# Second mixer: key and output transposes moved from TensorE to DMA

### What is the reference?

```python
h = rms_norm(x, norm_w)                       # x: (8, 2048, 1024)
proj = h @ w_in                               # split into the 11 parts that follow
a_q, a_k, a_v, a_gate, b_q, b_k, b_v, b_gate, b_low, m_a, m_b = split(proj)
y_a = (sliding_window_attention(rope(a_q), rope(a_k), a_v) * silu(a_gate)) @ w_a_proj
log_a = log_sigmoid(b_low @ b_gate_up + bias) / 16
# gated linear attention, 4 heads, key width 128, value width 256, per chunk:
#   q_e = q * exp(cumsum(log_a));  k_e = k * exp(-cumsum(log_a))
#   o   = tril(q_e k_e^T) v + q_e @ state;  state = decay * (state + k_e^T v)
o_b = rms_norm(gla(b_q, b_k, b_v, log_a), b_out_norm_w) * silu(b_gate)
y_b = o_b @ w_b_proj
merged = sigmoid(m_a) * y_a + sigmoid(m_b) * y_b
out = rms_norm(x + merged @ w_out, final_norm_w)
```

### What was edited?

The keys' transposes (`kT`) leave TensorE and ScalarE: SyncE issues one DMA transpose of the 128x1024 tile per group, SBUF to SBUF, as soon as KE is written, and it comes first among the group's transfers. The layout of KTOK changes to suit. The outputs' transposes (`obT`) of all groups but the last become one DMA transpose per block, into new SBUF tiles OBT that VectorE reads in place of PSUM; the last group's two blocks stay on TensorE. The residual loads `c_load` of a group's two output blocks move from the group before, where each followed a store, into the group that uses them; the y loads are put between the transposes. The list of semaphore names, which loses p_kT and a_kT and gains dkT, dob0 and dob1, is left out of the diff.

```diff
@@ -158,6 +158,7 @@
         sinkexp = sb("sinkexp", [128, 16], F32)
         small = sb("small", [128, 48], F32)
         neghalf = sb("neghalf", [128, 4], F32)
+        OBT = [sb("obt%d" % i, [128, 8, 128], BF16) for i in range(2)]
         epsb = sb("epsb", [128, 1], F32)
 
 
...
@@ -183,7 +184,7 @@
         VB = [r1b[:, 0, 0:1024], r1b[:, 0, 1024:2048], r1b[:, 1, 0:1024]]
         QE = r1b[:, 1, 1024:2048].rearrange("p (h t) -> p h t", h=4)
         KE = r1b[:, 2, 0:1024].rearrange("p (h t) -> p h t", h=4)
-        KTOK = r1b[:, 2, 1024:2048].rearrange("p (b h d) -> p b h d", b=2, h=4)
+        KTOK = r1b[:, 2, 1024:2048].rearrange("p (h b d) -> p h b d", h=4, b=2)
         C = R2[:, 0:2, :].rearrange("p a (h n) -> p (a h) n", h=2)
         EB = R2[:, 2, :].rearrange("p (h t) -> p h t", h=4)
         WO = RA[:, 0:8192].rearrange("p (u k c) -> p u k c", u=2, k=8)
...
@@ -244,7 +245,7 @@
 
             def claim_tp(freed_by, count):
 
-                if tp_freed[0] is not None and tp_freed[0] != ("v_oT", tp_freed[0][1]) or freed_by in ("a_kT", "a_gk"):
+                if tp_freed[0] is not None and tp_freed[0] != ("v_oT", tp_freed[0][1]) or freed_by == "a_gk":
                     e.wait_ge(s[tp_freed[0][0]], tp_freed[0][1])
                 tp_freed[0] = (freed_by, count)
 
...
@@ -447,13 +448,6 @@
                     m = e.matmul(att4[:, h, :], lhsT=KE[:, h, tok(n % 2)], rhs=QE[:, h, tok(n % 2)], start=True, stop=True)
                 m.then_inc(s["p_att"], 1)
 
-            def kT(g):
-                claim_tp("a_kT", g + 1)
-                for b in range(2):
-                    for h in range(4):
-                        m = e.transpose(out=tp8[:, 4 * b + h, :], in_=KE[:, h, tok(b)], identity=ident[:])
-                m.then_inc(s["p_kT"], 1)
-
             def o(n):
                 e.wait_ge(s["v_atm"], n + 1)
                 if n % 2 == 1:
...
@@ -470,12 +464,12 @@
                 if n == NBLK - 1:
                     return
                 if pair == 0:
-                    e.wait_ge(s["a_kT"], n // 2 + 1)
+                    e.wait_ge(s["dkT"], 16 * (n // 2 + 1))
                 else:
                     e.wait_ge(s["v_inc"], 2 * n + 1)
                 for hh in range(2):
                     h = 2 * pair + hh
-                    m = e.matmul(pk4[:, hh * 256:(hh + 1) * 256], lhsT=KTOK[:, n % 2, h, :],
+                    m = e.matmul(pk4[:, hh * 256:(hh + 1) * 256], lhsT=KTOK[:, h, n % 2, :],
                                  rhs=VB[n % 3][:, h * 256:(h + 1) * 256], start=True, stop=True)
                 m.then_inc(s["p_inc"], 1)
 
...
@@ -577,7 +571,6 @@
                     YA(2 * NG - 2)
                 lb = (g + 1) // 2
                 att(n0)
-                kT(g)
                 GB(2 * g)
                 o(n0)
                 inc(n0, 0)
...
@@ -601,13 +594,15 @@
                     GK(lb, 3)
                 MB(2 * g + 1)
                 inc(n1, 1)
-                obT(n0)
                 if nxt:
                     V(n0 + 2)
                     V(n0 + 3)
+                else:
+                    obT(n0)
                 if g:
                     OUT(n0 - 2)
-                obT(n1)
+                if not nxt:
+                    obT(n1)
                 if g:
                     OUT(n0 - 1)
                 if g % 2 == 0 and g < NG - 2:
...
@@ -799,7 +794,7 @@
                 e.wait_ge(s["a_enb"], g + 1)
                 if g > 0:
                     e.wait_ge(s["p_att"], 2 * g)
-                    e.wait_ge(s["p_kT"], g)
+                    e.wait_ge(s["dkT"], 16 * g)
                 t0 = (g % 2) * 256
                 e.tensor_tensor(out=KE, in0=quad(("KE", g)), in1=C[:, :, t0:t0 + 256], op=ALU.mult).then_inc(s["v_ke"], 1)
 
...
@@ -839,10 +834,13 @@
 
             def obT(n):
                 g, b = n // 2, n % 2
-                e.wait_ge(s["p_ob"], n + 1)
+                if g == NG - 1:
+                    e.wait_ge(s["p_ob"], b + 1)
+                else:
+                    e.wait_ge(s["dob%d" % b], 16 * (g + 1))
                 if b == 0:
                     e.wait_ge(s["v_sgb"], 2 * g + 2)
-                t2 = tp8.rearrange("p (h t) i -> p h t i", t=2)
+                t2 = (tp8 if g == NG - 1 else OBT[b][:]).rearrange("p (h t) i -> p h t i", t=2)
                 o2 = gr(g).rearrange("p (h t) n -> p h t n", t=2)
                 for half in range(2):
                     m = e.scalar_tensor_tensor(out=o2[:, :, half, tok(b)], in0=t2[:, :, half, :], scalar=bnwT[:, half:half + 1],
...
@@ -1136,12 +1134,6 @@
                     e.wait_ge(s["p_inc"], 2 * (n - 2))
                 e.activation(out=VB[n % 3], in_=bank(("V", n))[:], func=AF.Copy).then_inc(s["a_V"], 1)
 
-            def kT(g):
-                e.wait_ge(s["p_kT"], g + 1)
-                if g > 0:
-                    e.wait_ge(s["p_inc"], 4 * g)
-                e.activation(out=KTOK.rearrange("p b h d -> p (b h) d"), in_=tp8, func=AF.Copy).then_inc(s["a_kT"], 1)
-
             def sq_o(n):
                 e.wait_ge(s["p_o"], n + 1)
                 if n > 0:
...
@@ -1498,6 +1489,20 @@
                 e.dma_start(out=hr(g, True).rearrange("p k t -> p (k t)"), in_=hscr[g]
                             ).then_inc(s["dh%d" % ((g + NG) % RING)], 16)
 
+            def kT(g):
+                e.wait_ge(s["v_ke"], g + 1)
+                if g > 0:
+                    e.wait_ge(s["p_inc"], 4 * g)
+                e.dma_start_transpose(out=KTOK.rearrange("p h b d -> p (h b) d"), in_=KE.rearrange("p h t -> p (h t)")
+                                      ).then_inc(s["dkT"], 16)
+
+            def obT(n):
+                b = n % 2
+                e.wait_ge(s["v_ob"], n + 1)
+                if n >= 2:
+                    e.wait_ge(s["v_obT"], n - 1)
+                e.dma_start_transpose(out=OBT[b][:], in_=OB[b]).then_inc(s["dob%d" % b], 16)
+
             def y_store(i):
                 e.wait_ge(s["v_ya"], i + 1)
                 e.dma_start(out=yscr[i], in_=YS[i % 2][:].rearrange("p c t -> p (c t)")).then_inc(s["dys%d" % (i % 2)], 16)
...
@@ -1572,21 +1577,35 @@
                     e.dma_start(out=fnw_bc[:], in_=fnorm_w.partition_broadcast(128)).then_inc(s["dlate"], 16)
             h_reload(3)
             for g in range(NG):
+                last = g == NG - 1
+                kT(g)
+                if g > 1:
+                    c_load(2 * g - 2)
                 if g == 0:
                     y_store(2 * NG - 2)
                     y_load(0)
+                else:
+                    y_load(2 * g)
+                if not last:
+                    obT(2 * g)
+                if g > 1:
+                    c_load(2 * g - 1)
+                if g == 0:
                     y_store(2 * NG - 1)
                     y_load(1)
                 else:
-                    y_load(2 * g)
                     y_load(2 * g + 1)
+                if not last:
+                    obT(2 * g + 1)
                 if g + 4 < NG:
                     h_reload(g + 4)
                 if g:
                     c_store(2 * g - 2)
-                    c_load(2 * g)
+                    if last:
+                        c_load(2 * g)
                     c_store(2 * g - 1)
-                    c_load(2 * g + 1)
+                    if last:
+                        c_load(2 * g + 1)
             c_store(NBLK - 2)
             for j in range(2):
                 cols = slice(512 * j, 512 * j + 512)
```

More of the change, by code:

```diff
@@ L29 @@
 SEM_NAMES = (
-    "dx0 dx1 dx2 dconst dpos0 dpos1 dnw dgup dlate dlow dkv dtab dcs0 dcs1 dsw dswk dhs0 dhs1 dhs2 dhs3 dh0 dh1 dh2 dh3 "
+    "dx0 dx1 dx2 dconst dpos0 dpos1 dnw dgup dlate dlow dkv dtab dcs0 dcs1 dsw dswk dkT dob0 dob1 dhs0 dhs1 dhs2 dhs3 dh0 dh1 dh2 dh3 "
     "dys0 dys1 dyl0 dyl1 dxb0 dxb1 dst0 dst1 "
     "p_hT p_Q p_KV p_GA p_MA p_YA p_sc p_pv p_oT p_LOW p_GK p_QE p_KE p_V p_GB p_MB p_YB p_OUT "
-    "p_att p_kT p_o p_inc p_ob "
+    "p_att p_o p_inc p_ob "
     "v_set v_tab v_var v_h v_rqB v_rqA v_rkB v_kv v_msk v_den v_rec v_on v_sga v_oT v_ya "
     "v_spl v_low v_gup v_scan v_qe v_ke v_atm v_vo v_ob v_sgb v_inc v_obT v_yb v_mrg v_cadd v_vc v_fin "
-    "a_tab a_sinkexp a_sq a_hT a_exp a_tga a_tma a_gk a_ln a_dec a_eb a_enb a_V a_kT a_sqo a_tgb a_tmb a_csq "
+    "a_tab a_sinkexp a_sq a_hT a_exp a_tga a_tma a_gk a_ln a_dec a_eb a_enb a_V a_sqo a_tgb a_tmb a_csq "
     "g_set g_sel g_rs g_T g_K g_rso g_S g_mrg g_rc"
```

### What did one profiled run look like?

One profiled execution on the slowest core, in us unless ns is written; L12 is line 12 of the kernel. 1 busy time (PEld: TensorE's weight loads), 2 busy tenths in 40 slices (PEclk: granted clock), 3 DMA queues, 4 the chain that ended last, 5 costly groups with the idle time before them and its releaser, 6 DMA issues.

```text
span 756.3 us, 16405 instructions; the slowest of 8 cores (750.6 to 756.3 us)
## 1 busy us (share of the span) xinstructions
PE 688.5 (91%) x6320; PEld 548.9 (73%) x6320; DVE 430.9 (57%) x682; ACT 274.3 (36%) x419; POOL 186.3 (25%) x152
## 2 busy tenths in 40 slices
PE   0618799999999999999999999999999999999993
PEld 0516688888888888886987858778587685876961
DVE  5545657676768777663554464454644545554453
ACT  2232343434343434235332453324532236232321
POOL 3024101112111111120141421504215043160420
PEclk9959799999999999999999999999999999999997
DMA  9999922328632223189985014121130120302113
GB/s 198 192 188 237 185 71 78 112 78 172 169 113 78 85 78 112 51 179 177 178 175 103 22 35 126 44 73 54 42 126 16 41 87 15 127 15 70 57 42 139
DMA packets 33194, 78.28 MB, mean 103 GB/s; under 512 B 4475, under 2 KB 7163, under 8 KB 33118
## 3 DMA queue, kind: packets, MB, share of 16 engines
q1 hardware_dynamic: 22142, 55.54, 24.3%
q0 software_dynamic: 10976, 21.69, 18.3%
HBM read 71.91 MB, written 17.56 MB: 118 GB/s over the span
## 4 chain that ended last, share of the span: by engine, by line
PE 81%; DVE 5%; issue 5%; DMA 4%; ACT 3%; POOL 1%; DVEq 0%; SPq 0%; POOLq 0%; ACTq 0%
PE bigB L260 27%; PE bigA L260 27%; PE bigA L270 7%; PE bigB L270 6%; PE ps L311 2%; DMA ws<-w_units 2%; PE pk L323 2%; DMA r<-r 1%; PE tp L334 1%; PE ps L464 1%; PE tp L487 1%; PE pk L478 1%; PE ps L466 1%; DVE r L637 1%; PE tp L278 1%
## 5 line engine op out<-in xcount | busy, mean ns | idle before, releaser
L260 PE MATMUL bigB<-hR,ws 128*128 128x256 bf16 x1568 | 184.7, 277 | 0.1
L260 PE MATMUL bigA<-hR,ws 128*128 128x256 bf16 x1504 | 174.7, 275 | 4.6 <-DMA ws<-w_units 4.6
L260 PEld LDWEIGHTS bigB<-hR,ws 128*128 128x128 bf16 x1568 | 154.3, 100 | 22.8 <-issue 2.4
L260 PEld LDWEIGHTS bigA<-hR,ws 128*128 128x128 bf16 x1504 | 146.8, 99 | 25.6 <-issue 6.5
L1085 ACT ACTIVATE ra<-ps 128x1024 bf16<-128x1024 f32 x60 | 61.3, 1022 | 84.5 <-PE ps L311 84.5
L1319 POOL TENSOR_TENSOR ra<-r 128x1024 bf16<-128x1024 f32 x16 | 37.6, 2349 | 149.4 <-DMA r<-r 149.4
L260 PE MATMUL bigA<-GR,ws 128*128 128x256 bf16 x544 | 62.2, 273 | 2.6 <-DVE r L794 1.0
L260 PEld LDWEIGHTS bigA<-GR,ws 128*128 128x128 bf16 x544 | 52.6, 98 | 9.9 <-issue 3.8
L717 DVE TENSOR_TENSOR ra<-ra,maskF 128x1024 bf16<-128x1024 bf16 x60 | 52.1, 869 | 11.4 <-ACT ra L1085 11.4
L260 PE MATMUL bigB<-GR,ws 128*128 128x256 bf16 x480 | 54.8, 272 | 1.5 <-DVE GR L744 0.8
L260 PEld LDWEIGHTS bigB<-GR,ws 128*128 128x128 bf16 x480 | 46.5, 98 | 7.7 <-issue 2.1
(11 more groups left out here) (170 smaller groups left out, 1035.2 us busy)
## 6 DMA issues: line engine op xcount, KB each, us to landing
ws<-w_units POOLq DMA_DIRECT2D x18, 1024.0 KB, 17.1
x<-x SPq DMA_DIRECT2D x27, 512.0 KB, 4.1
r<-r SPq DMA_DIRECT2D x64, 128.0 KB, 2.3
out<-x SPq DMA_DIRECT2D x15, 512.0 KB, 4.8
hscr<-hR SPq DMA_DIRECT2D x8, 512.0 KB, 2.9
yscr<-ys SPq DMA_DIRECT2D x16, 256.0 KB, 2.6
hR<-hscr SPq DMA_DIRECT2D x8, 512.0 KB, 3.4
ys<-yscr SPq DMA_DIRECT2D x16, 256.0 KB, 2.6
```

Of the source, the lines that this page charges most:

```text
L260: m = e.matmul(p[:, c * 256:(c + 1) * 256], lhsT=w[:, k, c * 128:(c + 1) * 128], rhs=src[:, k, :], start=(k == 0), stop=(k == 7))
```

### How long did it take before?

| | |
|---|---|
| three runs, lowest, median, highest | 755.93, 777.95, 835.64 us |
| profiled execution, its own time | 757.88 us |
| its span, slowest core (all cores) | 756.3 us (750.6 to 756.3) |
| busy: TensorE matmul (PE), VectorE (DVE), ScalarE (ACT), GpSimd (POOL) | 91%, 57%, 36%, 25% of the span |
| chain that ended last, by engine | PE 81%, DVE 5%, issue 5%, DMA 4%, ACT 3% |

### What did the forecast say?

TensorE was taken to bound the second pass; removing key transposes (4.9 us) and output transposes (8.5) saves 13.4 us, with half taken off in part of the groups: 749 us, 8 times in 10 between 741 and 774.

### What happened to the run time?

New time over old: 1.0203, so slower.

The changed kernel takes 771.26 us (770.79 to 771.67, four runs), against 755.93 and 757.00 us for the kernel before: 1.0203 times the time, 95% interval 1.0185 to 1.0220.

A forecast was written before the change was run, and what follows sets the result against it.

The forecast's parts named there:

- TensorE bounds the second pass, so work taken from it comes off the end: Second pass, 440 to 757 us: TensorE busy 301.3 of 317 us, so removed work shortens the kernel nearly one for one.
- A batch of eight transposes costs 8 times 76 ns, in all 13.4 us: TensorE, second pass: 64 key transposes save 4.9 us and 112 output transposes 8.5, at about 76 ns each.
- The saving reaches the end but for half of it in part of the groups: Whole second pass: half of the 13.4 us saving taken off in part of the groups, giving 749 us.
- ceiling: Whole kernel: the most the removed transposes could save, 13.4 us or 1.8%, so over 2% was out of reach.
- The key transpose has 6.9 us and, at the rate of a plain transfer behind an output store, just fits: Each group's start: keys ready at 604.5 us, needed at 611.4; the transpose would land near 609.5 to 611.
- which the prediction counted as harmless: Residual loads moved into the group that uses them: needed only late in their group; no cost given.
- The outputs' transposes have the time of several projections: Output blocks, second pass: their DMA transposes have several projections' time to land; no cost given.
- the sum: Second pass: transposes taken from TensorE, 4.9 us for keys and 8.5 for outputs, together 13.4 us.
- The way to the other side: a transpose of some 10 us in every group, 774 us: Key transpose behind the store: TensorE stands about 4 us in 8 groups, 32 less 13 us; slower by over 2%: 0.23.

### Why was the prediction wrong?

The main cause of the outcome is one group out of eight. In group 0 of the second pass the DMA engines are full of weight loads (90% of their time between 367 and 385 us), and the first key transpose, issued in the middle, lands after 17.6 us in place of 3.1; an output transpose of the same group, issued behind two more weight loads, takes 13.6 in place of 2.8. TensorE stands 11.5 and 7.9 us for them on the core traced, and runs the first projection after each at a lower clock, 6.1 and 5.5 us in place of 3.7. With only that group's transposes put back on TensorE the kernel took 751.96 us, 0.9944 times the kernel before; with only its keys' put back 760.40 us; with all of them on DMA 771.26 us, 1.0203 times. With all on DMA and two of the weight loads held until the key transpose had landed, that transpose landed after 6.3 us and its wait fell from 11.5 to 0.3 us.

- *TensorE bounds the second pass, so work taken from it comes off the end.* Right. In groups 1 to 7, where no transpose is late, the pass is 5.1 us shorter.
- *A batch of eight transposes costs 8 times 76 ns, in all 13.4 us.* Mis-sized. Busy time divided by count includes the pipelined end of the last matmul, which the next instruction overlaps. The price on the engine is from start to start: before, the attention scores of a block start at 607.00, eight transposes at 607.23 and the next projection at 607.67; after, scores at 622.16 and the projection at 622.39. A batch is worth 0.44 us, and 22 of them 9.7, not 13.4. Group 7, which loses only its key batch, is shorter by just that (32.8 to 32.3 us). The two lines from before:

```profile
607.23 0.61 PE L454 MATMUL tp<-ident,r 128*128 128x128 bf16 x8
607.67 3.66 PE L260 MATMUL bigB<-hR,ws 128*128 128x256 bf16 x32
```

- *The saving reaches the end but for half of it in part of the groups.* (The 749 us predicted take off half of the whole saving.) Right in kind: groups 1 to 7 lose 19 batches, 8.4 us, and gain 5.1. TensorE's waits for the scaled queries at a group's end rose from 1.6 to 3.4 us, and 1.0 us for the residual add came new, together 2.8 of the 3.3 us that are missing. That reads as TensorE, with less to do, reaching a chain of VectorE, ScalarE and GpSimd that was already close; no run tested it. About half of the corrected ceiling is what the kernel with group 0's transposes back on TensorE keeps, 4.2 us by its ratio.
- *The key transpose has 6.9 us and, at the rate of a plain transfer behind an output store, just fits.* Right for seven groups, even pessimistic: it landed 3.0 to 3.3 us after its issue, with output stores issued some 2 us ahead of it. It depends on the order of SyncE's queue: with the residual loads put back in front of it, it was issued about 5 us late and the kernel took 785.7 us. The move of these loads, which the prediction counted as harmless, is what lets the transposes fit.
- *The outputs' transposes have the time of several projections.* Too wide, though it did no harm in groups 1 to 6, where they landed after 2.7 to 2.8 us. In group 0 VectorE asked for the late one 3.8 us after its issue, about one projection, and the small steps that TensorE needs stand behind it in VectorE's order.
- **The step that failed** is to have taken the landing time of a plain transfer from 500 to 740 us, where the DMA engines are mostly idle (19% busy with SyncE's queue), for all eight groups. Group 0 lies outside that stretch. There the landing took 17.6 and 13.6 us, and the two waits and the low clock behind them, 23.8 us, are a term that the sum does not have. The profile of before had the warning: the DMA line of its 40 slices stands at 8 to 9 tenths from about 320 to 400 us, and between 355 and 440 us its plain stores of 256 KB took 8.3 us to land (median of three), against 2.6 us for loads of that size later:

```profile
DMA  9999922328632223189985014121130120302113
```

```profile
yscr<-ys SPq DMA_DIRECT2D x3, 256.0 KB, 8.3
```

That price would have told the sign and not the size: the key transpose was issued at 367.4 us and TensorE was ready for it at 373.6, so at 8.3 us it would have waited about 2 us, by estimate, and not 11.5. On TensorE the transposes used no DMA engine.
- *The way to the other side: a transpose of some 10 us in every group, 774 us.* The number came close, the mechanism did not. Transposes are not slow by themselves; two that meet the weight loads are. The measured 771.26 us lies inside the stated 741 to 774 us because of this other mechanism, and that is luck.

The Trainium skill says the rule that was passed over, in "DMA: Bandwidth & Descriptors", section "Issuing engines are not separate DMA queues": transfers issued from different engines run on the same 16 DMA engines and interleave. The trace agrees: GpSimd's loads and SyncE's transposes share them, and holding back two of the loads cut the wait from 11.5 to 0.3 us.

### What carries over to other kernels?

A transfer that replaces work on a compute engine has to be priced in every stage where it runs, with the DMA load and the landing times of that stage; one stage in which the engines are full of prefetches can cost more than all the others save. Where the stages differ, keep the old path for the crowded one: here that turned 2.0% slower into 0.6% faster. Ask, too, which waits stand ahead of the transfer in the queue that issues it. And price short matmuls from start to start, not by busy time.

### What did the runs show of the hardware?

A DMA transpose of 128x1024 bf16 within SBUF landed in 2.7 to 3.3 us in groups 1 to 7, where the DMA engines were not full, nearly as a plain load of 256 KB did (2.6), and held SyncE's queue for 1.22 us at issue, where a plain one held it for 0.3 to 0.5. The profile's page counts 27,707 packets under 512 B in place of 4,475, about 1,056 for each of the 22 transposes.

TensorE's clock went to its lower level over the first wait: in the stretch from 380 to 390 us the granted clock was 0.50, which is 1.2 GHz. TensorE had stood for 11.5 us up to 385.1, and the projection that followed took 6.13 us in place of 3.66.

```profile
380.00:390.00 10.00, 4.92 (x24) 3.50 (x25) 0.77 (x2) 0.00 (x0) 1.04 (x1) 0.50 0.60 127
```

The gate multiply got slower where it reads its input from SBUF in place of PSUM while GpSimd works. The same place in the kernel before, then the timeline of the changed kernel in group 5, where GpSimd works beside it, and later where it hardly does:

```profile
630.88 1.40 DVE L848 SCALAR_TENSOR_TENSOR GR<-tp,cst_sb,GR 128x512 bf16<-128x512 bf16 x2
```

```profile
645.59 3.92 DVE L846 SCALAR_TENSOR_TENSOR GR<-obt,cst_sb,GR 128x512 bf16<-128x512 bf16 x2
646.60 2.35 POOL L1330 TENSOR_TENSOR S_f<-S_f,dec 128x1024 f32<-128x1024 f32 x1
657.70 1.41 DVE L846 SCALAR_TENSOR_TENSOR GR<-obt,cst_sb,GR 128x512 bf16<-128x512 bf16 x2
```

Two multiplies take 3.9 us beside GpSimd's, which itself takes 2.35 us in place of 1.90, and 1.4 where it has next to nothing to do; from PSUM they took 1.4 in both places. The Trainium skill has this in "SBUF — State Buffer", section "Who interferes with whom": a VectorE instruction with two inputs in SBUF contends with a GpSimd instruction that reads SBUF; one with at most one SBUF input does not, outside the modes in which VectorE uses both of its port pairs. The trace agrees: 3.9 us against 1.4. The only wait of TensorE in groups 1 to 7 that names this multiply is one of 0.8 us in the last group, where it reads PSUM and the kernel before has the same wait, so a cost in the total is not shown.
